# Two layers on one core: gate, up and branch-gate units with both token parts in one 512-column product

## The chip, the core and the metric

The kernel runs on one core of one Trainium2 chip. The metric is the device time of one execution in microseconds. Engines are called PE (matrix products; its weight loads are shown apart), DVE (vector), ACT (scalar), POOL (GpSimd) and SP (here the queue of the weight transfers).

## The reference, cut to what matters

A batch of 256 tokens of width 1024 goes through two layers, all in float32. Cut to the parts that the change touches:

```python
# first layer
n = rmsnorm(h, norm_mix_pre); proj = n @ w_in
gates = sigmoid(proj[..., o2:]).reshape(b, s, 3, d)       # 3 x 1024 columns: 12 "gate" units
merged = gates[0]*y_pool + gates[1]*y_sb + gates[2]*y_x   # three branches
h = h + rmsnorm(merged @ w_out, norm_mix_post)
n2 = rmsnorm(h, norm_ffn_pre)
gu = n2 @ w_ffn_in                                        # 2 x 2816 columns: 11 "g" and 11 "u" units
ff = (silu(gu[..., :2816]) * gu[..., 2816:]) @ w_ffn_out  # 11 "down" units
h = h + rmsnorm(ff, norm_ffn_post)
# second layer
n = rms_norm(h, g_mix); qa, ka, va, qb, kb, vb, qi, ki, wi, ga, gb = split(n @ w_in_2)
mixed = sigmoid(ga) * (o_a @ w_proj_a) + sigmoid(gb) * (o_b @ w_proj_b)   # ga, gb: 8 "gate2" units
h = h + mixed @ w_out_2
h = h + hier_moe(rms_norm(h, g_ffn), ...)                 # 32 experts, 2 per token
out = rms_norm(h, g_final)
```

The attention of both layers (stick-breaking and memory heads in the first; causal heads and heads over 64 selected tokens in the second) is computed between the gate units.

## The kernel before

**Units.** Each weight matrix is cut into units of 8 KB per partition: 8 chunks of 128 rows by 256 columns (256 rows by 1024 columns for "down", 4 or 2 chunks for "merge"). For exactness near float32 every unit is split in two parts that PE takes at its fast rate: ACT rounds the weights to a high part `w_hi` (L1076, in the loop L1086), DVE subtracts to get the low part `w_lo` (L1334, L1344). This is called a split. The activations are split too (`x_hi`, `x_lo`, or `o_hi`, `o_lo`). A product is then three: high by high, high by low and low by high (`three`, L682 to L684). Form B has the weights as the stationary operand, 128 columns of them, and 256 tokens as the moving one; a unit has two halves `nb` of 128 weight columns and 8 chunks `c`, so 16 pairs of three products of 256 columns, and both halves fill one PSUM bank of 512.

**The order.** It is written out by `step_plan`: every engine walks the same list of steps and issues what is its own part of each. At the step of unit u, ACT and DVE first split unit u+2 (ACT mostly one earlier, behind its copy); SP loads a unit when the one three before has been split (ring of three slots). In the first layer's gate stage a "heads" step follows every second gate unit, in the second layer's every one. It holds, for up to six heads at different stages, products on PE, exponentials on ACT and the softmax arithmetic on DVE. Engines run their queues strictly in this order.

**Banks.** Dense units alternate between the banks 0 and 1 (`bank_of`), so PE waits before unit u for the copy of unit u-2 (`bank_before`, `wait_out`). A gate or gate2 unit is copied whole by one ACT instruction of 128x512 (L1113). In the feed-forward loop g has bank 0 and u bank 1; "down" accumulates in banks 4 to 7. DVE reads g from PSUM and scales it (L1526), ACT applies silu (L1264), DVE reads and scales u (L1530), multiplies (L1533) and splits the result (L1539, L1541). `row(n)` turns the inverse norms into a row, for the feed-forward part in bank 2.

**The end.** Behind the dense part come the routing and the 32 experts. Their 6 MB of float32 weights each are streamed by SP; the first expert loads wait for `merged_ready`, `lo_ready` and `unit_done`.

Of the kernel before, what the change touches and what calls it, by code (L numbers as in the profile page):

```python
# [165 lines left out]
BY_VECTOR = ("merge", "u", "out", "out2")  # L166

# [90 lines left out]
def layers_kernel(nc, a, table, windows, out):  # L258
# [25 lines left out]
    x_hi = put("x_hi", [P, KC, T], F32R)  # L284
    x_lo = put("x_lo", [P, KC, T], F32R)
# [117 lines left out]
    for u, x in enumerate(units):  # L403
        if x["form"] == "F":
            continue
        bank = {"g": 0, "u": 1}.get(x["name"], turn % 2)
        turn = bank + 1
        bank_of[u], bank_before[u] = bank, last_in.get(bank)
        last_in[bank] = u
# [25 lines left out]
    half_ready, sig_ready = sem("minus_half_ready"), sem("gate_sigmoid")  # L435
    row_kept, gate2_scaled = sem("row_kept"), sem("gate2_scaled")
# [35 lines left out]
    def outs(u, vector):  # L472

        return sum((x["name"] in BY_VECTOR) == vector for x in units[:u + 1] if x["form"] != "F")

    def wait_out(eng, u):

        if units[u]["name"] in BY_VECTOR:
            eng.wait_ge(out_dve, outs(u, True))
        else:  # L480
            eng.wait_ge(out_act, outs(u, False))
# [195 lines left out]
    def _(pe):  # L677
# [8 lines left out]
        def unit(u):  # L686
            x = units[u]
            kc, cols, s = x["kc"], x["cols"], u % 3
            hi = w_hi[:, s, 0:kc * cols].rearrange("p (c n) -> p c n", c=kc)
            lo = w_lo[:, s, 0:kc * cols].rearrange("p (c n) -> p c n", c=kc)  # L690
            pe.wait_ge(lo_ready, u + 1)
            if x["form"] == "F":
                return down(x["i"], hi, lo)
            if bank_before[u] is not None:
                wait_out(pe, bank_before[u])
            part_ready = None
            if u in after_norm:
                n = after_norm.index(u)
                part_ready = lambda c: pe.wait_ge(x_ready, 4 * n + c // 2 + 1)
            elif u in (out0, out20):  # L700
                n = 4 if u == out20 else 0
                part_ready = lambda c: pe.wait_ge(merged_ready, n + c // 2 + 1)
            dense(x, bank_of[u], hi, lo, part_ready).then_inc(unit_done, 1)

        def dense(x, bank, hi, lo, part_ready=None):
# [4 lines left out]
            if x["form"] == "A":  # L710
                for tb in range(TB):
                    for c in range(kc):
                        if part_ready and tb == 0 and c % 2 == 0:
                            part_ready(c)
                        tok = slice(P * tb, P * tb + P)
                        last = three(ps[:, bank, cols * tb:cols * tb + cols], a_hi[:, o + c, tok],
                                     a_lo[:, o + c, tok], hi[:, c, :], lo[:, c, :], c == 0, c == kc - 1)
            elif x["form"] == "B":
# [30 lines left out]
        def triple(i):  # L749

            for j in range(3):
                x, s = units[S2 + j], (S2 + j) % 3
                pe.wait_ge(lo_ready, i * 3 + (S2 - 3 + j + 1))
                shape = dict(c=x["kc"])
                hi = w_hi[:, s, :].rearrange("p (c n) -> p c n", **shape)
                lo = w_lo[:, s, :].rearrange("p (c n) -> p c n", **shape)
                if j == 2:
                    down(i - 1, hi, lo)
                    continue
                if j == 0:  # L760
# [3 lines left out]
                dense(x, j, hi, lo).then_inc(unit_done, 1)  # L764
# [3 lines left out]
        def row(n):  # L768

            pe.wait_ge(root_done, norm_event[n] + 1)  # L770
            for tb in range(TB):
                scale = stat[:, norm_event[n], 6 + tb:7 + tb].to_broadcast([P, P])
                last = mm(ps[:, 6 if n < 2 else 2, P * tb:P * tb + P], scale, ident, start=True, stop=True)
# [269 lines left out]
    def _(act):  # L1043
# [47 lines left out]
        def evacuate(u):  # L1091
# [82 lines left out]
        for step, *arg in plan:  # L1174
# [33 lines left out]
            elif step == "unit":  # L1208
# [52 lines left out]
            elif step == "ffn":  # L1261
                def gate(i):
                    act.wait_ge(gate_out, i + 1)
                    fn(silu_g[:, :], silu_g[:, :], ACT.Silu).then_inc(out_act, 1)  # L1264

                def triple(i):
                    for j in range(3):
                        split_ffn(i, j)
                        if j == 0:
                            gate(i)  # L1270

                for j in range(2):
                    split(G0 + j + 2)
                    if j == 0:
                        gate(0)
# [38 lines left out]
    def _(dve):  # L1314
# [45 lines left out]
        def take_row(n):  # L1360

            dve.wait_ge(row_done, n + 1)
            ins = v.tensor_copy(rstd_row[:, :], ps[:, 6 if n < 2 else 2, 0:T])
# [157 lines left out]
        def ffn():  # L1521
            def gate(i, done):
# [3 lines left out]
                v.tensor_tensor(halves(silu_g[:, :]), halves(ps[:, 0, :]), row_twice, ALU.mult).then_inc(gate_out, 1)  # L1526

            def up(i, done):
                dve.wait_ge(unit_done, done)
                v.tensor_tensor(halves(act_f[:, :]), halves(ps[:, 1, :]), row_twice, ALU.mult).then_inc(out_dve, 1)  # L1530
                dve.wait_ge(out_dve, i + (outs(G0 - 1, True) + 1))
                dve.wait_ge(out_act, i + (outs(G0 - 1, False) + 1))
# [34 lines left out]
        for step, *arg in plan:  # L1567
# [40 lines left out]
            elif step == "unit":  # L1608
# [5 lines left out]
                if units[u]["name"] == "merge":  # L1614
# [244 lines left out]
```

## Time and profile before

| | us |
|---|---|
| median of 3 runs | 1150.59 (1150.2 to 1153.31) |
| profiled execution | 1149.9 |
| its span | 1148.1 |
| mean granted clock of PE | 0.938 of full |
| DVE, ACT busy | 528.4, 359.9 |
| gate stage, first layer | about 89 to 174 |
| feed-forward part | about 249 to 438 |
| gate stage, second layer | about 547 to 610 |
| experts | from about 685 |

The span runs from the first to the last instruction of the profiled execution; the execution's own time has 1.8 us more around it. Matrix products overlap in the records: each has its own time, but the next one starts before it ends, so the distance between starts tells the rate. An engine's idle time costs something only where another engine then waits for it.

### The profile page before, as it was taken

Reading aid. Unit: us, or ns where it says so; the run is one execution under the profiler, and the core shown is the slowest. Engines: PE = TensorE matmul, PEld = TensorE weight load, DVE = VectorE, ACT = ScalarE, POOL = GpSimd, SP = SyncE. Lnnn points to the kernel's source line nnn. Section 1 sums busy time; section 2 is a strip of 40 time slices with the busy share of each in tenths; the row PEclk is TensorE's granted clock in tenths of the full one; section 3 lists DMA queues with packets and bytes.
Section 4 is the critical chain, followed back from the end, with each engine's and each line's share of the span. In section 5 each row is a group of like instructions: output and inputs, shape, how many; then the busy total and the mean of one; then the engine's idle time right before and its main releaser. Section 6 shows DMA issues by size and latency. Waiting matters only on the chain.

```text
span 1148.1 us, 23491 instructions
## 1 busy us (share of the span) xinstructions
PE 949.9 (83%) x10355; PEld 839.9 (73%) x10355; DVE 528.4 (46%) x859; ACT 359.9 (31%) x541; POOL 46.3 (4%) x43
## 2 busy tenths in 40 slices
PE   5999999889999997999999877757675767576654
PEld 5999998889999996899988866645454545454542
DVE  4545766756655656778876641212121212121212
ACT  4444555454333335343656421010100010001011
POOL 0100001300000000000110200000000000000000
PEclk9999999899999999999999979998889698889897
DMA  9754423646555553445434977999999999999993
GB/s 333 228 184 138 152 69 111 230 135 214 183 180 186 183 176 119 154 144 181 148 132 158 346 318 288 404 428 427 428 429 429 428 429 429 428 429 429 429 427 140
DMA packets 109521, 310.02 MB, mean 270 GB/s; under 512 B 5685, under 2 KB 92409, under 8 KB 96665
## 3 DMA queue, kind: packets, MB, share of 16 engines
q1 hardware_dynamic: 107712, 304.66, 69.6%
q0 software_dynamic: 1008, 4.20, 1.0%
q8 instruction: 43, 0.70, 0.3%
q10 hardware_dynamic: 744, 0.35, 0.1%
q14 instruction: 14, 0.11, 0.0%
HBM read 308.14 MB, written 1.05 MB: 269 GB/s over the span
## 4 chain that ended last, share of the span: by engine, by line
PE 53%; issue 41%; DVE 3%; ACT 1%; POOL 1%; DMA 0%; ACTq 0%; POOLq 0%; DVEq 0%
PE ps L682 16%; PE ps L683 16%; PE ps L684 16%; PE ps L937 1%; DVE w_lo L1334 1%; PE ps L848 1%; PE ps L836 0%; PE ps L780 0%; DMA rows<-in_g_mix 0%; PE ps L826 0%; PE ps L815 0%; PE ps L814 0%; DVE h L1424 0%; POOL stat L628 0%; ACT junk L1194 0%
## 5 line engine op out<-in xcount | busy, mean ns | idle before, releaser
L682 PE MATMUL ps<-x_hi,w_hi 128*128 128x256 f32 x928 | 266.6, 287 | 0.0
L683 PE MATMUL ps<-x_lo,w_hi 128*128 128x256 f32 x928 | 262.7, 283 | 0.0
L684 PE MATMUL ps<-x_hi,w_lo 128*128 128x256 f32 x928 | 262.7, 283 | 0.0
L1334 DVE TENSOR_TENSOR w_lo<-arena,w_hi 128x2048 fp32r<-128x2048 f32 (+3 forms) x83 | 166.3, 2006 | 53.5 <-ACT w_hi L1076 53.0
L1011 PE MATMUL ps<-arena,xg 128*32 128x128 f32 x3968 | 133.4, 295 | 59.4 <-DMA arena<-in_w 52.3
L682 PEld LDWEIGHTS ps<-x_hi,w_hi 128*128 128x128 f32 x928 | 177.2, 191 | 5.4 <-issue 4.3
L683 PEld LDWEIGHTS ps<-x_lo,w_hi 128*128 128x128 f32 x928 | 177.3, 191 | 1.6 <-issue 1.0
L684 PEld LDWEIGHTS ps<-x_hi,w_lo 128*128 128x128 f32 x928 | 177.2, 191 | 0.2
L1011 PEld LDWEIGHTS ps<-arena,xg 128*32 128x32 f32 x3968 | 120.1, 119 | 76.0 <-DMA arena<-in_w 63.6
L1076 ACT ACTIVATE w_hi<-arena 128x2048 fp32r<-128x2048 f32 (+3 forms) x83 | 138.4, 1670 | 37.7 <-PE ps L684 27.9
L1021 PE MATMUL ps<-arena,hid_T 128*32 128x256 f32 x992 | 72.0, 439 | 55.4 <-DMA arena<-in_w 35.7
L1021 PEld LDWEIGHTS ps<-arena,hid_T 128*32 128x32 f32 x992 | 33.7, 122 | 84.6 <-issue 42.9
L1794 DVE TENSOR_TENSOR hid<-silu_e,ps 128x128 f32<-128x128 f32 x32 | 11.9, 371 | 181.4 <-ACT silu_e L1297 181.4
L682 PE MATMUL ps<-w_hi,x_hi 128*128 128x256 f32 x256 | 77.4, 303 | 12.2 <-DVE w_lo L1334 11.5
L987 PEld LDWEIGHTS ps<-one_hot,n 128*128 128x128 f32 x256 | 61.8, 336 | 25.1 <-DVE one_hot L1780 23.8
L987 PE MATMUL ps<-one_hot,n 128*128 128x128 f32 x256 | 63.3, 425 | 19.2 <-DVE one_hot L1780 19.2
L683 PE MATMUL ps<-w_lo,x_hi 128*128 128x256 f32 x256 | 75.2, 294 | 0.0
L684 PE MATMUL ps<-w_hi,x_lo 128*128 128x256 f32 x256 | 75.1, 293 | 0.0
L1802 DVE COPY y_quad<-ps 32x256 f32<-32x256 f32 x64 | 27.2, 424 | 98.7 <-PE ps L1021 97.7
L1344 DVE TENSOR_TENSOR w_lo<-arena,w_hi 128x2048 fp32r<-128x2048 f32 x24 | 55.0, 2292 | 31.2 <-ACT w_hi L1086 31.2
L682 PEld LDWEIGHTS ps<-w_hi,x_hi 128*128 128x128 f32 x256 | 52.1, 203 | 14.6 <-DVE w_lo L1334 12.2
L1297 ACT ACTIVATE silu_e<-ps 128x128 f32<-128x128 f32 x32 | 8.9, 277 | 171.4 <-PE ps L1011 171.4
(272 smaller groups left out, 1291.9 us busy)
## 6 DMA issues: line engine op xcount, KB each, us to landing
arena<-in_w SPq DMA_DIRECT2D x90, 2048.0 KB, 23.3
arena<-in_w_in SPq DMA_DIRECT2D x43, 1024.0 KB, 5.3
arena<-in_w_ffn_in SPq DMA_DIRECT2D x22, 1024.0 KB, 5.1
arena<-in_w_ffn_out SPq DMA_DIRECT2D x11, 1024.0 KB, 4.9
arena<-in_w_out SPq DMA_DIRECT2D x8, 1024.0 KB, 6.1
arena<-in_w SPq DMA_DIRECT2D x6, 1024.0 KB, 9.3
third_w<-in_w SPq DMA_DIRECT2D x3, 2048.0 KB, 12.8
arena<-in_w_mem_kv SPq DMA_DIRECT2D x2, 1024.0 KB, 5.9
```

Source lines behind the costliest of these rows:

```text
L682: mm(dst, l_hi, r_hi, start=start, stop=False)
L683: mm(dst, l_hi, r_lo, start=False, stop=False)
L684: return mm(dst, l_lo, r_hi, start=False, stop=stop)
L848: mm(o[:, 0:T], v[:, 0, :], r[:, 0:T], start=True, stop=False)
L987: last = mm(ps[:, 2 + c // 4, P * (c % 4):P * (c % 4) + P], n3[:, tb, c:D:KC], one_hot[:, tb, :], start=tb == 0, stop=tb == 1)
L1011: last = mm(ps[SLOTS * g:SLOTS * g + SLOTS, 4 + e % 2, P * n:P * n + P], xg[:, c, SLOTS * e:SLOTS * e + SLOTS], places[n][:, c, P * g:P * ...
L1021: last = mm(ps[SLOTS * g:SLOTS * g + SLOTS, 7, 0:UC], hid_T[:, SLOTS * b:SLOTS * b + SLOTS], places[2][:, b, UC * g:UC * g + UC], start=b ...
L1076: fn(w_hi[:, u % 3, 0:n], ring[:, u % 3, 0:n], ACT.Copy).then_inc(hi_ready, 1)
L1334: v.tensor_tensor(w_lo[:, u % 3, 0:n], ring[:, u % 3, 0:n], w_hi[:, u % 3, 0:n].bitcast(F32), ALU.subtract).then_inc(lo_ready, 1)
L1344: v.tensor_tensor(w_lo[:, s, :], ring[:, s, :], w_hi[:, s, :].bitcast(F32), ALU.subtract)\
L1794: v.tensor_tensor(hid[:, :].rearrange("p (b i) -> p i b", b=4), silu_e[:, :].rearrange("p (i b) -> p i b", b=4), ps[:, 4 + e % 2, P:2 * P] ...
L1802: v.tensor_copy(y_quad[SLOTS * e:SLOTS * e + SLOTS, UC * g:UC * g + UC], ps[SLOTS * g:SLOTS * g + SLOTS, 7, 0:UC]).then_inc(e_yD, 1)
```

## The change

`x_hi` and `x_lo` become one tensor `x_both`, so that one product with the stationary `w_hi` can have both token parts as a moving operand of 2 x 256 columns. It writes a whole bank: high by high in its first half, high by low in its second. The third product, `w_lo` by `x_hi`, is added to the second half. A pair of half and chunk has two products in place of three, and each half `nb` of a unit has a bank of its own. The two halves of a bank must be summed on the way out: ACT copies the second half (the cross terms), DVE adds the first from PSUM. It is done for gate, gate2, g and u; the other units stay.

gate and gate2 units take banks 0 and 1, each unit both. PE waits ahead of each half for the sum of the same half of the unit before (`half_out`), ACT and DVE take the first half while PE works on the second. g has banks 0 and 1, u 2 and 3; the row of the feed-forward norm moves to bank 6.

```diff
+BY_HALF = ("gate", "gate2")
+FFN_BANKS = {"g": (0, 1), "u": (2, 3)}
...
-    x_hi = put("x_hi", [P, KC, T], F32R)
-    x_lo = put("x_lo", [P, KC, T], F32R)
+    x_both = put("x_both", [P, 2, KC, T], F32R)
+    x_hi, x_lo = x_both[:, 0, :, :], x_both[:, 1, :, :]
...
+        if x["name"] in BY_HALF:
+            banks = (0, 1)
+        elif x["name"] in ("g", "u"):
+            banks = FFN_BANKS[x["name"]]
+        else:
+            banks = (turn % 2,)
+            turn += 1
...
+        def both_products(bank, hi, lo, nb, part_ready=None):
+
+            for c in range(KC):
+                if part_ready and nb == 0 and c % 2 == 0:
+                    part_ready(c)
+                col = slice(P * nb, P * nb + P)
+                mm(ps[:, bank, :].rearrange("p (a b) -> p a b", a=2), hi[:, c, col], x_both[:, :, c, :],
+                   start=c == 0, stop=False)
+                last = mm(ps[:, bank, T:2 * T], lo[:, c, col], x_hi[:, c, :], start=False, stop=c == KC - 1)
+            return last
+
+        def gate_unit(u, hi, lo):
+
+            for nb, ended in ((0, half_done), (1, unit_done)):
+                if bank_before[u][nb] is not None:
+                    wait_out(pe, *bank_before[u][nb])
+                both_products(nb, hi, lo, nb).then_inc(ended, 1)
...
                 if j == 0:
-                    pe.wait_ge(gate_out, i)
+                    pe.wait_ge(gate_read, i)
...
-            elif name in ("gate", "gate2"):
-                dst = (gates if name == "gate" else gates2)[:, 2 * j:2 * j + 2, :]
-                fn(dst.rearrange("p a b -> p (a b)"), full, ACT.Copy).then_inc(out_act, 1)
...
+                elif units[u]["name"] in BY_HALF:
+                    g = gates if units[u]["name"] == "gate" else gates2
+                    for nb in range(2):
+                        if nb == 0:
+                            act.wait_ge(half_done, by_half.index(u) + 1)
+                        else:
+                            act.wait_ge(unit_done, u + 1)
+                        fn(g[:, 2 * units[u]["j"] + nb, :], ps[:, nb, T:2 * T], ACT.Copy).then_inc(half_cross, 1)
...
+                    fn(silu_g[:, :].rearrange("p (a b) -> p a b", a=2), ps[:, 0:2, T:2 * T], ACT.Copy)\
+                        .then_inc(gate_cross, 1)
...
+                def up(i, done):
+                    act.wait_ge(unit_done, done)
+                    if not (isinstance(i, int) and i == 0):
+                        act.wait_ge(act_ready, i)
+                    fn(act_f[:, :].rearrange("p (a b) -> p a b", a=2), ps[:, 2:4, T:2 * T], ACT.Copy)\
+                        .then_inc(up_cross, 1)
...
-                v.tensor_tensor(halves(silu_g[:, :]), halves(ps[:, 0, :]), row_twice, ALU.mult).then_inc(gate_out, 1)
+                dve.wait_ge(gate_cross, i + 1)
+                v.tensor_tensor(halves(silu_g[:, :]), halves(silu_g[:, :]), ps[:, 0:2, 0:T], ALU.add)\
+                    .then_inc(gate_read, 1)
+                dve.wait_ge(gate_read, i + 1)
+                v.tensor_tensor(halves(silu_g[:, :]), halves(silu_g[:, :]), row_twice, ALU.mult).then_inc(gate_out, 1)
...
-                v.tensor_tensor(halves(act_f[:, :]), halves(ps[:, 1, :]), row_twice, ALU.mult).then_inc(out_dve, 1)
+                dve.wait_ge(up_cross, i + 1)
+                v.tensor_tensor(halves(act_f[:, :]), halves(act_f[:, :]), ps[:, 2:4, 0:T], ALU.add).then_inc(out_dve, 1)
                 dve.wait_ge(out_dve, i + (outs(G0 - 1, True) + 1))
+                v.tensor_tensor(halves(act_f[:, :]), halves(act_f[:, :]), row_twice, ALU.mult).then_inc(up_scaled, 1)
...
+                if units[u]["name"] in BY_HALF:
+                    g = gates if units[u]["name"] == "gate" else gates2
+                    for nb in range(2):
+                        part = g[:, 2 * units[u]["j"] + nb, :]
+                        dve.wait_ge(half_cross, 2 * by_half.index(u) + nb + 1)
+                        v.tensor_tensor(part, part, ps[:, nb, 0:T], ALU.add).then_inc(half_out, 1)
```

On PE, at the second gate unit of the first layer, there stood (names are the program's tensors; L682 to L684 are `three`):

```order
L684 MATMUL ps<-x_hi,w_lo 128x256
L682 MATMUL ps<-x_hi,w_hi 128x256 [waits unit_out_act,w_lo_ready]
L683 MATMUL ps<-x_lo,w_hi 128x256
L684 MATMUL ps<-x_hi,w_lo 128x256
L682 MATMUL ps<-x_hi,w_hi 128x256
```

In its place there is now, with the handover between its two halves at the end (L729 and L731 are the two products of `both_products`):

```order
L731 MATMUL ps<-x_both,w_lo 128x256
L729 MATMUL ps<-x_both,w_hi 128x512 [waits gate_half_out,w_lo_ready]
L731 MATMUL ps<-x_both,w_lo 128x256
L729 MATMUL ps<-x_both,w_hi 128x512
...
L731 MATMUL ps<-x_both,w_lo 128x256
L729 MATMUL ps<-x_both,w_hi 128x512 [waits gate_half_out]
L731 MATMUL ps<-x_both,w_lo 128x256
```

Three products have become two, and the wait for ACT's copy of the unit two before has become two waits, each for DVE's sum of the same half of the unit directly before.

On DVE, in the first layer's gate stage, from the last softmax work of one heads step to the next heads step, there stood:

```order
L1476 SCALAR_TENSOR_TENSOR head_prob_74<-ps,head_score_72 128x384
L1477 TENSOR_TENSOR head_expo_76<-ps,head_prob_74 128x384
L1478 TENSOR_TENSOR head_prob_74<-head_prob_74,tab 128x384
L1334 TENSOR_TENSOR w_lo<-arena,w_hi 128x2048 x2
L1457 TENSOR_TENSOR head_expo_75<-head_expo_75,ps 128x384
```

and now:

```order
L1536 SCALAR_TENSOR_TENSOR head_prob_73<-ps,head_score_71 128x384
L1537 TENSOR_TENSOR head_expo_75<-ps,head_prob_73 128x384
L1538 TENSOR_TENSOR head_prob_73<-head_prob_73,tab 128x384
L1394 TENSOR_TENSOR w_lo<-arena,w_hi 128x2048
L1686 TENSOR_TENSOR gates<-gates,ps 128x256 x2
L1394 TENSOR_TENSOR w_lo<-arena,w_hi 128x2048
L1686 TENSOR_TENSOR gates<-gates,ps 128x256 x2
L1517 TENSOR_TENSOR head_expo_74<-head_expo_74,ps 128x384
```

The two sums of each gate unit stand behind the split of the unit two ahead, and the first of them behind all work of the heads step before.

## Rows read from the trace of the kernel before

In the order of time the columns are start and duration in us, engine, line, operation, output and inputs, and in brackets the idle time before it with its releaser. In a row of a stretch they are its bounds and length, then the busy time (and the instructions) of PE, PE's weight loads, DVE, ACT and POOL, the granted TensorE clock as a share of full speed, the DMA engines' busy share and the GB/s.

**Rows 1.** The page's first part, busy time of the engines.

```profile
PE 949.9 (83%) x10355; PEld 839.9 (73%) x10355; DVE 528.4 (46%) x859; ACT 359.9 (31%) x541; POOL 46.3 (4%) x43
```

**Rows 2.** Busy time of the engines in four stretches.

```profile
50.00:200.00 150.00, 149.27 (x1211) 142.92 (x1210) 93.07 (x125) 78.19 (x110) 2.97 (x2) 1.00 0.42 131
250.00:430.00 180.00, 180.00 (x1290) 170.57 (x1289) 107.50 (x89) 69.50 (x48) 0.72 (x1) 1.00 0.54 179
460.00:600.00 140.00, 140.00 (x1114) 127.93 (x1113) 110.12 (x228) 67.96 (x110) 9.57 (x6) 1.00 0.47 148
750.00:1148.00 398.00, 256.08 (x4472) 191.03 (x4461) 73.97 (x171) 35.15 (x97) 0.69 (x1) 0.86 0.96 408
```

**Rows 3.** Order of time, PE: products of g and u, then down.

```profile
294.76 0.28 PE L682 MATMUL ps<-x_hi,w_hi 128*128 128x256 f32 x1
...
306.04 0.19 PEld L684 LDWEIGHTS ps<-x_hi,w_lo 128*128 128x128 f32 x1
306.16 0.28 PE L684 MATMUL ps<-x_hi,w_lo 128*128 128x256 f32 x1
306.28 0.40 PE L682 MATMUL ps<-w_hi,o_hi 128*128 128x512 f32 x1
...
311.52 0.39 PE L684 MATMUL ps<-w_hi,o_lo 128*128 128x512 f32 x1
```

**Rows 4.** Order of time, DVE and ACT in that turn of the loop.

```profile
300.72 0.69 DVE L1526 TENSOR_TENSOR silu_g<-ps,rstd_row 128x512 f32<-128x512 f32 x1 [1.43 <-PE ps L684]
...
301.98 1.90 ACT L1086 ACTIVATE w_hi<-arena 128x2048 fp32r<-128x2048 f32 x1
```

**Rows 5.** Order of time around two units of the first layer's gates.

```profile
131.81 0.39 PE L682 MATMUL ps<-x_hi,w_hi 128*128 128x256 f32 x1
...
137.01 2.28 DVE L1334 TENSOR_TENSOR w_lo<-arena,w_hi 128x2048 fp32r<-128x2048 f32 x1
...
137.87 0.60 ACT L1113 ACTIVATE gates<-ps 128x512 f32<-128x512 f32 x1 [2.71 <-PE ps L684]
...
147.13 0.39 PE L682 MATMUL ps<-x_hi,w_hi 128*128 128x256 f32 x1
```

**Rows 6.** Order of time at another pair, and DVE at the last one.

```profile
102.18 0.39 PE L682 MATMUL ps<-x_hi,w_hi 128*128 128x256 f32 x1
...
108.66 2.29 DVE L1334 TENSOR_TENSOR w_lo<-arena,w_hi 128x2048 fp32r<-128x2048 f32 x1
...
168.91 1.22 DVE L1334 TENSOR_TENSOR w_lo<-arena,w_hi 128x1024 fp32r<-128x1024 f32 x1
```

**Rows 7.** Order of time in the second layer's gates.

```profile
550.55 2.29 DVE L1334 TENSOR_TENSOR w_lo<-arena,w_hi 128x2048 fp32r<-128x2048 f32 x1 [1.66 <-ACT w_hi L1076]
552.76 0.28 DVE L1685 MAX8 best<-work 128x8 f32<-128x128 f32 x1
...
560.20 2.29 DVE L1334 TENSOR_TENSOR w_lo<-arena,w_hi 128x2048 fp32r<-128x2048 f32 x1
...
561.68 0.39 PE L682 MATMUL ps<-x_hi,w_hi 128*128 128x256 f32 x1
...
570.19 0.29 DVE L1445 CUSTOM_DVE_ANT_0 head_score<-ps,tab 128x128 f32<-128x128 f32 x1 [0.43 <-PE ps L815]
...
576.97 0.42 DVE L1467 CAST o_hi<-ps 128x256 fp32r<-128x256 f32 x1 [0.52 <-PE ps L853]
...
578.59 0.29 DVE L1445 CUSTOM_DVE_ANT_0 head_score<-ps,tab 128x128 f32<-128x128 f32 x1 [0.74 <-PE ps L815]
```

**Rows 8.** Stretches with pauses of PE and behind them.

```profile
211.58:214.75 3.17, 0.00 (x0) 0.00 (x0) 3.14 (x3) 0.29 (x1) 3.09 (x2) 0.81 0.82 260
214.75:220.40 5.65, 5.64 (x26) 5.65 (x27) 4.40 (x3) 4.23 (x3) 1.08 (x1) 0.50 0.57 188
430.80:438.00 7.20, 5.70 (x24) 4.43 (x24) 3.51 (x4) 2.07 (x2) 0.00 (x0) 1.00 0.50 152
643.60:647.00 3.40, 3.40 (x16) 3.40 (x17) 2.66 (x3) 3.40 (x3) 0.00 (x0) 0.50 1.01 376
```

More of the change, by code:

```diff
@@ L405, in layers_kernel @@
             continue
[L406 to L409, printed above, removed]
+        if x["name"] in BY_HALF:
[5 more added lines that the diff above has]
+            turn += 1
+        bank_of[u], bank_before[u] = banks[0], [last_in.get(bank) for bank in banks]
+        for i, bank in enumerate(banks):
+            last_in[bank] = (u, i)
+    by_half = [u for u, x in enumerate(units) if x["name"] in BY_HALF]
     rope_of = {u: r for r, u in enumerate(u for u, x in enumerate(units) if x["name"] in ROPED)}
@@ L472, in outs, with wait_out @@
     def outs(u, vector):
-        return sum((x["name"] in BY_VECTOR) == vector for x in units[:u + 1] if x["form"] != "F")
-    def wait_out(eng, u):
-        if units[u]["name"] in BY_VECTOR:
+        return sum((x["name"] in BY_VECTOR) == vector for x in units[:u + 1]
+                   if x["form"] != "F" and x["name"] not in BY_HALF)
+    def wait_out(eng, u, half=1):
+        if units[u]["name"] in BY_HALF:
+            eng.wait_ge(half_out, 2 * by_half.index(u) + half + 1)
+        elif units[u]["name"] in BY_VECTOR:
             eng.wait_ge(out_dve, outs(u, True))
@@ L693, in unit @@
                 return down(x["i"], hi, lo)
-            if bank_before[u] is not None:
-                wait_out(pe, bank_before[u])
+            if x["name"] in BY_HALF:
+                return gate_unit(u, hi, lo)
+            for before in bank_before[u]:
+                if before is not None:
+                    wait_out(pe, *before)
             part_ready = None
@@ L760, in triple @@
                 if j == 0:
[L761 removed]
+                    pe.wait_ge(gate_read, i)
                 else:
                     pe.wait_ge(out_dve, i + outs(G0 - 1, True))
[L764 removed]
+                dense(x, 2 * j, hi, lo).then_inc(unit_done, 1)
         after_norm = (first["p"], first["mk"], first["g"], first["kiwi"])
@@ L772, in row @@
                 scale = stat[:, norm_event[n], 6 + tb:7 + tb].to_broadcast([P, P])
-                last = mm(ps[:, 6 if n < 2 else 2, P * tb:P * tb + P], scale, ident, start=True, stop=True)
+                last = mm(ps[:, 6 if n < 3 else 2, P * tb:P * tb + P], scale, ident, start=True, stop=True)
             last.then_inc(row_done, 1)
@@ L1269, in triple @@
                         if j == 0:
-                            gate(i)
+                            gate(i, i * 3 + (S2 - 3 + 1))
+                        elif j == 1:
+                            up(i, i * 3 + (S2 - 3 + 2))
                 for j in range(2):
@@ L1274, in _ @@
                     if j == 0:
-                        gate(0)
+                        gate(0, G0 + 1)
+                    else:
+                        up(0, G0 + 2)
                 ffn_loop(act, triple)
@@ L1613, in _ @@
                 used = u + 1
-                if units[u]["name"] == "merge":
+                if units[u]["name"] in BY_HALF:
+                    g = gates if units[u]["name"] == "gate" else gates2
+                    for nb in range(2):
+                        part = g[:, 2 * units[u]["j"] + nb, :]
+                        dve.wait_ge(half_cross, 2 * by_half.index(u) + nb + 1)
+                        v.tensor_tensor(part, part, ps[:, nb, 0:T], ALU.add).then_inc(half_out, 1)
+                elif units[u]["name"] == "merge":
                     dve.wait_ge(unit_done, u + 1)
```

13 lines of the change are left out of this document (11 added, 2 removed).

## The prediction

> **What bounds the kernel now.** I read the page's first part, then the table of stretches, then the order of time. PE is busy for 949.9 us, far ahead of DVE's 528.4 [rows 1]. The stretches [rows 2] sharpen it: from 50 to 200, 250 to 430 and 460 to 600 us PE is busy for 149.3 of 150, 180 of 180 and 140 of 140 us at full granted clock, DVE for 93, 107 and 110. These are the first layer's branch gates, the feed-forward loop and the second layer's branch gates; there each microsecond that PE saves or waits reaches the end of the dense part. From 750 us DMA is at 0.96 and PE at two thirds: the tail streams expert weights. Its loads wait for counters of the dense part (`merged_ready`, `lo_ready`, `unit_done` in the sync block), so it starts as much earlier or later. What decides is PE's handover from one gate unit to the next, and there it matters where DVE is in its queue, not how busy it is.
>
> **What is removed.** A 256-column unit of form B has 16 pairs of half and chunk with three products each. In the order of time [rows 3] the first product of a g and a u unit starts at 294.76, the last, the 96th, at 306.16: 11.40 / 95 = 120.0 ns from start to start. The 24 products of 512 columns behind them start from 306.28 to 311.52: 5.24 / 23 = 227.8 ns. (The 0.28 and 0.40 us in those rows are one product's own time, which overlaps its neighbours'.) Two products of 256 cost 240.0, one of 512 costs 227.8: 12.2 ns saved. 12 + 8 branch gates, 11 g and 11 u are 42 units, 672 pairs: 672 x 12.2 ns = **-8.2 us**, or 0.195 per unit, from 5.76 to 5.56. Bounds: the moving operand now has two runs of 256, which no row has. If they cost as two products, 0. If all that 120.0 has beyond 256 columns at 2.4 GHz (106.7) goes, 13.3 ns, -8.9. A loss isn't excluded; I allow one more 12.2 ns for the second run, +8.2. I take -8.2, the value of the nearest rows.
> The Trainium skill ("TensorE: Matmul & The Clock Gate", section "Back-to-back issue gap") has a rule against this: a product at full clock takes its columns over 2.4 GHz plus 2.5 ns, so that merging saves 2.5 ns, 1.7 us in all. The trace disagrees: it has 120.0 where the rule has 109.2.
>
> **What is added in the feed-forward loop.** ACT copies the cross half of g and of u (0.60 us each, as its copy of 128x512 [rows 5]), DVE gets two adds of 128x512 (0.69 each). The longest new chain of a turn [rows 4]: g has ended by 300.72; copy 0.60, add 0.69, scale 0.69, silu as long as a copy, 0.60, then ACT's high part 1.90 and DVE's low part 2.29 [rows 7] for the next g. That is 300.72 + 6.8 = 307.5, and the next g starts behind the last down product, at 311.52 + 0.23. 4.2 us are left. So the time that DVE and ACT have before PE comes round hides it: 0. With that cover gone it would be up to 1.3 us in each of 11 turns, 14 us.
>
> **What is added at the first layer's gates: a wait.** Before, units alternated between two banks and ACT had a whole unit's time to empty one. Now a unit fills both, half by half, and PE starts the next one when DVE has added this one's first half: within the 2.8 us of the second half. On DVE that add stands behind the split of the unit two ahead, and this behind all softmax work of the last heads step. Take the two units from 131.81 [rows 5]. The first ends at 131.81 + 0.10 (a slower first product) + 5.56 = 137.47. DVE comes out of the head work at 137.01; what follows a split starts 2.21 later (550.55 and 552.76 [rows 7]); the add takes 0.42, like DVE's 128x256 read of PSUM at 576.97 [rows 7]; and PE's weight load, 0.19 [rows 3], comes ahead of the product. ACT isn't the limit: its copy at 137.87 came after 2.71 us idle [rows 5], so it was free at 135.16, and even 0.60 for a half is in time. The next unit starts at 137.01 + 2.21 + 0.42 + 0.19 = 139.83: **PE stands for 2.35 us**. Queued behind are that unit and the next heads step, for whose products DVE and ACT wait in turn, so it isn't made up. At the pair from 102.18 DVE is free at 108.66 [rows 6], by the same sum 3.6. The pattern, a split that starts 4.4 to 6.5 us behind the pair's first product, stands at six pairs in all; the other four give 1.5 (the first pair), 2.7, 2.35 and, with a split of half the columns at 168.91 (1.22) [rows 6], 2.4. Six pairs: **+14.9 us**. Behind a pair's second unit PE has 147.13 - 131.81 - 2 x 5.76 = 3.8 us of head products, which hide ACT's copy and DVE's add, 1.0: nothing. The add's bounds, 0.28 (DVE on 128x128 [rows 7]) and 0.60 (ACT on 128x512 [rows 5]), move the seven waits by 1 us down or up.
>
> **And at the second layer's.** Here each unit has 2.4 us of head products behind it, which hide the adds. But at the first unit [rows 7] DVE ran from 552.76 without a real pause through top-k, select and the softmax of two heads to the split at 560.20; PE began the third unit at 561.68. The first unit now ends at 553.0, ACT's copy and DVE's second add near 554.0: everything starts 1.2 us later, the split at 561.4, and the third unit at 561.4 + 2.21 + 0.42 + 0.19 = 564.2, 2.5 later. With the 0.4 that two units had saved, **+2.9 us** of waiting. A turn takes 8.40 us before (570.19 to 578.59), 8.2 now; DVE was idle for 0.52 and 0.74 in it [rows 7], so worked for 7.14, and gets 0.84 more: 7.98. That just fits. If it misses by 0.4 in six turns, +2.4.
>
> **The clock.** Two pauses show what a stall can set off [rows 8]: after 3.17 us without a product, 26 products took 5.65 us with the granted clock at 0.50, the lower level of 1.2 GHz; from 643.60, behind a pause too, 16 took 3.40. At 120 ns these are 3.1 and 1.9, so a fall costs 1.5 to 2.5 us. The stretch from 430.8 to 438.0, with 1.5 us of it idle, stayed at 1.00. My stalls last 1.5 to 3.6. I count one fall, at the longest: **+1.9**.
>
> **Sum.** The profiled execution took 1149.9 us (span 1148.1), 0.7 less than the median of the runs. 1149.9 - 8.2 + 14.9 + 2.9 + 1.9 = 1161.4 against its own time, 1162 against the median of 1150.59.
>
> **Rivals.**
> (1) The saving prevails: DVE gets to the half banks in time, and -8.2 is left, 1142.4. For it: DVE is idle a third of the gate stage [rows 2]. Against: at all six pairs it is in head work just when PE needs it. It decides from DVE being free 3 us earlier.
> (2) The clock falls at nearly all stalls: seven at 1.9 are 13, 11 more than counted, 1173. For: the pause of 3.2 us did it. Against: five of seven stalls are shorter than 2.8 us, and 1.5 idle did nothing. The Trainium skill ("TensorE: Matmul & The Clock Gate", Part 1) states that an idling array falls to half clock and gets the full one back under sustained work; the trace agrees, 0.50 behind both pauses.
> (3) The merged product saves nothing, its cost going with columns and runs: 1170. Against: 227.8 against 240.0. The Trainium skill's 2.5 ns lies near it; by that the time would be 1168.
> (4) The delay is taken up further on. PE waits 3.17 us at 211.58 anyway [rows 8], and the tail is on DMA. If the tail took it all, 1150.6: no change. Against: that wait hangs on the merges and so on PE, and the tail's loads wait for the dense part's counters.
>
> **Chances.** Forecast 0.53, (2) 0.12, (3) 0.12, (1) 0.11, (4) 0.12. No change is within 0.3%, 1147.1 to 1154.0, about what a measurement of this kernel can tell. (1) is faster, (4) the same, the rest slower: 0.11, 0.12, 0.77. The forecast's own range is 1156 to 1168 (stalls off by 3, none to three falls). For 8 in 10 I leave out (1) and what of (2) lies above 1172, and reach down into (4): 1152 to 1172.
>
> **What would show it.** The merged product at 228 ns from start to start and no wait of PE in the feed-forward loop, which gets 4.3 us shorter (22 units x 0.195). In the waits, PE on DVE's add of gates: seven longer than 1 us, 17.8 in sum, the longest 3.6; six at the second unit behind a heads step, one at the third unit of the second layer's gates. One clock fall more in the dense part. The tail as long as before. I am wrong if PE goes through the gate units without pauses, or if a merged product takes 240 ns or more.

## Result, and the profile after

The changed kernel took 1170.93 us in the median of 4 runs (1165.63 to 1171.28), the kernel before beside it 1151.55 (4 runs): ratio 1.0156, 95% interval 1.0127 to 1.0184. That is slower, as forecast, and inside the range of 1152 to 1172, but 9 us above the 1162 of the likeliest case. The profiled execution took 1171.1 us. From the page after, the engines' busy time and the two groups of the new products (busy, mean ns, idle time before them and what ended it):

```profile
PE 956.8 (82%) x9683; PEld 811.5 (69%) x9683; DVE 555.6 (48%) x921; ACT 374.0 (32%) x583; POOL 44.5 (4%) x43
...
L729 PE MATMUL ps<-x_both,w_hi 128*128 128x512 f32 x672 | 245.3, 407 | 14.0 <-DVE gates L1686 14.0
L731 PE MATMUL ps<-x_both,w_lo 128*128 128x256 f32 x672 | 191.0, 284 | 0.0
```

PE has 672 instructions fewer than in [rows 1] and is busy longer, because part of its time runs at the lower clock. The stretches of [rows 2] after the change:

```profile
50.00:200.00 150.00, 136.65 (x872) 119.75 (x871) 87.17 (x129) 68.31 (x105) 0.00 (x0) 0.95 0.36 116
250.00:430.00 180.00, 174.96 (x948) 150.48 (x948) 122.81 (x123) 83.35 (x82) 1.97 (x3) 0.99 0.54 178
460.00:600.00 140.00, 137.31 (x997) 121.95 (x996) 107.37 (x208) 68.26 (x105) 5.86 (x5) 0.98 0.43 140
750.00:1169.00 419.00, 274.55 (x4774) 207.36 (x4773) 76.46 (x178) 37.09 (x102) 0.69 (x1) 0.85 0.95 405
```

The first layer's gates lost PE 12.6 us of busy time (149.27 to 136.65), and the granted clock there fell from 1.00 to 0.95. (The 5 idle us in the second row lie between 257.5 and 265.4, ahead of the loop, whose first product has moved from 248.77 to 265.83.) The waits name one releaser, DVE's add of a first gate half; total, times, longest:

```profile
PE ps L729 <- DVE gates L1686: 14.0, 7, 3.1
```

Seven times, as forecast: six in the first layer, one at the third unit of the second layer's gates. The worst pause and the one behind it, in the order of time:

```profile
107.35 0.37 ACT L1262 ACTIVATE gates<-ps 128x256 f32<-128x256 f32 x1
...
109.30 2.29 DVE L1394 TENSOR_TENSOR w_lo<-arena,w_hi 128x2048 fp32r<-128x2048 f32 x1
111.50 0.75 DVE L1686 TENSOR_TENSOR gates<-gates,ps 128x256 f32<-128x256 f32 x2
112.06 0.76 PE L729 MATMUL ps<-x_both,w_hi 128*128 128x512 f32 x1 [3.11 <-DVE gates L1686]
...
128.47 2.29 DVE L1394 TENSOR_TENSOR w_lo<-arena,w_hi 128x2048 fp32r<-128x2048 f32 x1
130.68 0.75 DVE L1686 TENSOR_TENSOR gates<-gates,ps 128x256 f32<-128x256 f32 x2
131.24 0.47 PE L729 MATMUL ps<-x_both,w_hi 128*128 128x512 f32 x1 [2.19 <-DVE gates L1686]
```

ACT had copied the first half at 107.7; its sum waited for DVE's head work and then for a split of 2.2 us, and PE for the sum. What the pauses do to the clock is in the units behind them (columns as in [rows 8]; a unit takes 5.5 us at full clock):

```profile
112.06:120.31 8.25, 8.25 (x32) 7.09 (x33) 2.81 (x3) 0.38 (x1) 0.00 (x0) 0.64 0.77 256
131.24:138.31 7.07, 7.07 (x31) 6.14 (x32) 2.80 (x3) 0.41 (x2) 0.00 (x0) 0.76 0.93 296
150.10:155.61 5.51, 5.51 (x32) 4.81 (x32) 2.82 (x3) 0.46 (x2) 0.00 (x0) 1.00 0.86 284
167.39:172.90 5.51, 5.51 (x32) 4.82 (x32) 2.90 (x3) 0.56 (x2) 0.00 (x0) 1.00 0.59 193
184.89:191.98 7.09, 7.09 (x31) 6.11 (x32) 1.74 (x3) 0.38 (x1) 0.00 (x0) 0.76 0.48 148
```

Three of these five ran partly at half clock: 2.74 + 1.56 + 1.58 = 5.9 us beyond 5.51.

The pause in the second layer, from the second unit's last product to the third unit's first, before and after:

```profile
559.91 0.28 PE L684 MATMUL ps<-x_hi,w_lo 128*128 128x256 f32 x1
...
561.68 0.39 PE L682 MATMUL ps<-x_hi,w_hi 128*128 128x256 f32 x1
```

```profile
576.53 0.28 PE L731 MATMUL ps<-x_both,w_lo 128*128 128x256 f32 x1
...
580.31 0.47 PE L729 MATMUL ps<-x_both,w_hi 128*128 128x512 f32 x1 [1.21 <-DVE gates L1686]
```

The distance, with head products in it, went from 1.77 to 3.78 us.

### The profile page after: what moved, and what is told of

It reads as the page before. It is cut to its first block, busy times and chain, and to the rows that moved or that the text cites. A ratio compares the mean times of both kernels' runs of the same rounds, so it can differ in the third digit from the quotient of the medians.

```text
span 1169.3 us, 22282 instructions
## 1 busy us (share of the span) xinstructions
PE 956.8 (82%) x9683; PEld 811.5 (69%) x9683; DVE 555.6 (48%) x921; ACT 374.0 (32%) x583; POOL 44.5 (4%) x43
## 4 chain that ended last, share of the span: by engine, by line
PE 48%; issue 41%; DVE 6%; ACT 3%; POOL 1%; DMA 0%; ACTq 0%; POOLq 0%; DVEq 0%
PE ps L729 12%; PE ps L697 9%; PE ps L699 8%; PE ps L698 8%; PE ps L731 6%; DVE w_lo L1394 2%; PE ps L976 1%; PE ps L887 1%; ACT head_prob L1196 1%; PE ps L819 0%; ACT w_hi L1115 0%; PE ps L875 0%; DMA rows<-in_g_mix 0%; DVE head_expo L1537 0%; DVE head_prob L1538 0%
## 5 line engine op out<-in xcount | busy, mean ns | idle before, releaser
L729 PE MATMUL ps<-x_both,w_hi 128*128 128x512 f32 x672 | 245.3, 407 | 14.0 <-DVE gates L1686 14.0
L731 PE MATMUL ps<-x_both,w_lo 128*128 128x256 f32 x672 | 191.0, 284 | 0.0
L729 PEld LDWEIGHTS ps<-x_both,w_hi 128*128 128x128 f32 x672 | 129.1, 192 | 49.7 <-DVE w_lo L1394 16.2
L731 PEld LDWEIGHTS ps<-x_both,w_lo 128*128 128x128 f32 x672 | 129.7, 193 | 0.4
L697 PE MATMUL ps<-w_hi,x_both 128*128 128x256 f32 x256 | 77.6, 303 | 12.2 <-DVE w_lo L1394 11.5
L1026 PE MATMUL ps<-one_hot,n 128*128 128x128 f32 x256 | 63.3, 425 | 19.2 <-DVE one_hot L1853 19.2
L697 PE MATMUL ps<-x_both,w_hi 128*128 128x256 f32 (+1 forms) x256 | 75.6, 295 | 0.0
L699 PE MATMUL ps<-w_hi,x_both 128*128 128x256 f32 x256 | 75.3, 294 | 0.0
L698 PE MATMUL ps<-w_lo,x_both 128*128 128x256 f32 x256 | 75.3, 294 | 0.0
L699 PE MATMUL ps<-x_both,w_lo 128*128 128x256 f32 (+1 forms) x256 | 73.1, 286 | 0.0
L698 PE MATMUL ps<-x_both,w_hi 128*128 128x256 f32 (+1 forms) x256 | 73.1, 286 | 0.0
```

The lines of the kernel that those rows point to most:

```text
L697: mm(dst, l_hi, r_hi, start=start, stop=False)
L698: mm(dst, l_hi, r_lo, start=False, stop=False)
L699: return mm(dst, l_lo, r_hi, start=False, stop=stop)
L729: mm(ps[:, bank, :].rearrange("p (a b) -> p a b", a=2), hi[:, c, col], x_both[:, :, c, :], start=c == 0, stop=False)
L731: last = mm(ps[:, bank, T:2 * T], lo[:, c, col], x_hi[:, c, :], start=False, stop=c == KC - 1)
L1026: last = mm(ps[:, 2 + c // 4, P * (c % 4):P * (c % 4) + P], n3[:, tb, c:D:KC], one_hot[:, tb, :], start=tb == 0, stop=tb == 1)
```

## Experiments

I read off the traces, beside the time, the gate stage (from the first gate product to the first merge product; before 89.53 to 177.25), the distance from one down unit's start to the next in the loop, and the total and number of PE's waits for DVE's gate sums. "Before" ran beside every group of runs, with medians from 1150.9 to 1151.6. The ratio isn't the quotient of the two medians (for the changed kernel that is 1.0168); where a reading hangs on the difference, the text gives both.

| kernel | median, us | ratio to before (95%) | gate stage | turn of loop | waits |
|---|---|---|---|---|---|
| before | 1151.1 | | 87.72 | 16.98 | none |
| changed | 1170.93 | 1.0156 (1.0127 to 1.0184) | 105.91 | 16.79 | 14.0, 7 |
| ffn_only | 1148.48 | 0.9982 (0.9970 to 0.9993) | as before | 16.79 | none |
| ffn_again | 1148.80 | 0.9990 (0.9976 to 1.0004) | as before | 16.79 | none |
| gates_only | 1168.32 | 1.0148 (1.0119 to 1.0177) | 104.78 | 16.98 | 13.9, 7 |
| unmerged | 1171.46 | 1.0182 (1.0160 to 1.0204) | 105.60 | 16.98 | 13.3, 7 |
| no_wait | 1148.08 | 0.9972 (0.9960 to 0.9984) | 86.29 | 16.79 | none |
| add_first | 1150.84 | 0.9997 (0.9982 to 1.0012) | 88.55 | 16.79 | 1.8, 2 |
| filled | 1163.32 | 1.0107 (1.0086 to 1.0127) | 99.88 | 16.79 | 2.5, 2 |
| one_run | 1169.71 | 1.0155 (1.0128 to 1.0183) | 105.89 | 16.79 | 13.9, 7 |
| ffn_grouped | 1146.61 | 0.9962 (0.9949 to 0.9975) | as before | 16.61 | none |
| ffn_gate2 | 1148.08 | 0.9977 (0.9963 to 0.9990) | as before | 16.79 | none |
| all_grouped | 1148.07 | 0.9980 (0.9964 to 0.9997) | 88.70 | 16.61 | 1.9, 2 |
| two_passes | 1152.34 | 1.0015 (1.0004 to 1.0026) | as before | 16.98 | none |

### Which part costs: ffn_only and gates_only

```diff
# ffn_only
-BY_HALF = ("gate", "gate2")
+BY_HALF = ()                      # gate units as in the kernel before
# gates_only
-FFN_BANKS = {"g": (0, 1), "u": (2, 3)}
+FFN_BANKS = {"g": (0,), "u": (1,)}   # g, u, their reads and dense() as before
```

> Only g and u units have the merged product; gate and gate2 units are as before. Theory (from the trace of the changed kernel: its feed-forward loop took 173.13 us where it was 175.42, so 0.10 us per unit): the loop gives 2.3 us and nothing else moves, 1151.5 - 2.2 = 1149.3. Rival, the size of my forecast (12.2 ns per pair, 0.195 us per unit): 1147.2. Rival, the tail swallows what the dense part gains: 1151.5. In the trace no wait of PE in the loop and as many stretches at half clock as before.

> Only gate and gate2 units have the merged product and the two half banks; g and u are as before. If the whole loss comes from the gate units: the changed kernel plus the loop's gain, 1170.9 + 2.2 = 1173.1. Rival, the loss comes partly from the loop or from what lies behind it (new copies and adds on ACT and DVE): clearly under 1170.9, the more so the more of it is there. The pauses of PE before every second gate unit stand in the trace as in the changed kernel, 1.5 to 3.3 us.

ffn_only gained 2.6 us (2.1 by the ratio); its 1148.48 lies between the expected 1149.3 and the rival's 1147.2, and the turn of 16.79, 0.094 us less per unit, speaks for the smaller saving. The new copies and adds of the loop cost nothing: PE waits once in it, 1.34 us for DVE ahead of the last down unit, and the kernel before has the same wait. gates_only lost 17.3.

By its time gates_only missed: 1173.1 was expected, and 1168.3, 2.6 us under the changed kernel, is what its rival asked for. The trace speaks against the rival. The loop, from its first g product to its last down product, takes 188.67 us in gates_only, 188.65 before and 186.23 in the changed kernel, so the loop does give 2.4 back. What made gates_only shorter all the same stands elsewhere: its gate stage begins 1.1 us earlier and is 1.1 shorter (the clock fall behind the second pause cost 1.6 us and not 2.7), the last dense stretch is 1.3 and the tail 1.4 shorter. So the loss is the gate units', and the loop gives a small gain back.

### Is it the wait for DVE: no_wait

```diff
-v.tensor_tensor(part, part, ps[:, nb, 0:T], ALU.add)
+v.tensor_tensor(part, part, part, ALU.add)
# PE, ahead of a half bank last filled by a gate unit:
-pe.wait_ge(half_out, ...)          # DVE's add
+pe.wait_ge(half_cross, ...)        # ACT's copy
```

> Merged products as in the changed kernel, but DVE's add of a gate half reads SBUF in both operands instead of PSUM (so the gates lack their first partial sum), and PE waits for ACT's copy of the half alone. DVE does as much work as before at the same place. Theory: the wait for DVE's add was the cause of the pauses and they of the extra stretches at half clock, so both go and only the saving is left: 1151.5 - 4.5 = 1147. Rival, ACT's copies come as late as DVE's adds: pauses of 1 to 3 us stay and the time is 1160 or more. Rival, the clock falls for another reason (the merged product's pattern of work): no pauses, but half-clock stretches stay and the time is near 1153.

It took 1148.08, 1147 was expected. (Its gates are wrong, as the first partial sum is left out; DVE's and PE's work is as long.) First product of the gate stage and first of the merges, of the changed kernel and then of no_wait:

```profile
89.17 0.58 PE L729 MATMUL ps<-x_both,w_hi 128*128 128x512 f32 x1
...
195.08 0.39 PE L697 MATMUL ps<-o_hi,w_hi 128*128 128x256 f32 x1
```

```profile
89.36 0.58 PE L729 MATMUL ps<-x_both,w_hi 128*128 128x512 f32 x1
...
175.65 0.39 PE L697 MATMUL ps<-o_hi,w_hi 128*128 128x256 f32 x1
```

105.91 against 86.29 us, and the stage is 1.43 shorter than before: 0.12 for each of its 12 units. PE never waits for ACT's copies, and with the pauses the half clock in that stage is gone too.

### Is it the place in DVE's queue: add_first

```diff
-if not ending:
+if not ending and units[u]["name"] not in BY_HALF:
     split(u + 2)
 ...
 for nb in range(2):
     ...                                             # DVE's add of half nb
+    if nb == 0:
+        split(u + 2)
```

> The changed kernel with one instruction moved: at a gate unit DVE adds the first half ahead of the split of the unit two ahead, instead of behind it. Theory (PE waits because that add stands behind a split of 2.2 us behind the heads step): each pause gets 2.2 us shorter, so five of six first-layer pauses fall to 0 to 0.2 and the longest to 1.1; the second layer's shrinks too. With the three clock falls gone and the saving of 4.5 us: 1148 to 1151. Rival, the split is then late for PE two units on (its w_lo is the one that is waited for): pauses move to the weight wait and the time stays above 1160.

Moving the split behind the first add takes back 20 us: 1150.84, no change against before. DVE at a gate unit of add_first, and its waits:

```profile
125.85 0.42 DVE L1686 TENSOR_TENSOR gates<-gates,ps 128x256 f32<-128x256 f32 x1 [1.08 <-ACT gates L1262]
126.19 2.28 DVE L1394 TENSOR_TENSOR w_lo<-arena,w_hi 128x2048 fp32r<-128x2048 f32 x1
128.62 0.42 DVE L1686 TENSOR_TENSOR gates<-gates,ps 128x256 f32<-128x256 f32 x1
```

```profile
PE ps L729 <- DVE gates L1686: 1.8, 2, 0.9
```

The sum now stands at once behind the copy and the split behind it, and that split is not late for anyone. Two pauses of about 1 us are left where DVE comes out of its head work last, at the second and at the sixth place. One was expected; at the sixth the split has half the columns (1.22 us), so moving it gave only that much. In the second layer PE stood for 1.64 us (558.78 to 560.42) ahead of the head products before the third unit, against 0.91 before (559.91 to 560.82).

### What is the clock's part: filled

```diff
+i = by_half.index(u)
+if i in (3, 5, 7, 9, 11):
+    pe.wait_ge(*((pool_out, 1) if i == 3 else (expo_ready, i - 4)))
+    for _ in range(25 if i == 3 else 17):
+        mm(ps[:, 6, 0:T], hi[:, 0, 0:P], x_hi[:, 0, :], start=True, stop=True)
```

> The changed kernel with 25 (at the second pause) or 17 (at the third to sixth) unneeded products of 256 columns issued into a bank that nobody reads while PE would wait; they last 3.0 and 2.0 us, less than the pause. PE is busy instead of idle, and the wait is as long as it was. Theory (three of the six pauses are followed by half clock, which costs 5.9 us): no half clock behind these pauses, first-layer gate stage 5 to 6 us shorter, 1165. Rival, the slow stretches come from something else, such as waits in the units behind: the time stays at 1171. Rival, the fillers delay PE: above 1171.

The units behind the second, third and sixth pause of filled:

```profile
110.98:116.52 5.54, 5.54 (x31) 4.85 (x32) 2.90 (x3) 0.39 (x1) 0.00 (x0) 1.00 0.87 273
127.35:132.89 5.54, 5.54 (x32) 4.85 (x32) 2.90 (x3) 0.52 (x2) 0.00 (x0) 1.00 0.87 272
179.42:185.06 5.64, 5.64 (x33) 4.89 (x32) 1.83 (x3) 0.38 (x1) 0.00 (x0) 1.00 0.59 186
```

Full clock in all, with the pauses nearly as long as in the changed kernel (107.68 to 110.98 is 3.30, there 3.39). The stage is 6.0 us shorter (105.91 to 99.88), the kernel 7.6 by the medians and 5.6 by the ratios. Products that compute nothing made it faster, which shows that the half clock was the pauses' doing and its price about 6 us; the other 12.2 us over the 87.72 of before are the pauses less the saving.

### What the merged product gives: unmerged and one_run

```diff
# unmerged
-mm(ps[:, bank, :] as 2 x T, hi, x_both[:, :, c, :], start=c == 0, stop=False)
+mm(ps[:, bank, 0:T], hi, x_hi[:, c, :], start=c == 0, stop=False)
+mm(ps[:, bank, T:2 * T], hi, x_lo[:, c, :], start=False, stop=False)
# one_run
-x_both = put("x_both", [P, 2, KC, T], F32R)
+x_both = put("x_both", [P, KC, 2, T], F32R)
```

> The changed kernel with all its half banks, copies, adds and waits, but each 512-column product issued as two of 256 columns. It gives the price of the merged product alone. By the traces' 7 ns a pair: 672 x 7 = 4.7 us, less what disappears at six first-layer units whose time stands ahead of a stall, 1170.9 + 4 = 1175. By my forecast's 12.2 ns: 1178. If the merged product saves nothing: 1170.9. The loop then takes 175.4 us again.

> The changed kernel with the token parts laid out so that the 512 moving columns are one run in memory instead of two runs of 256, 8 KB apart. Theory one: a pair takes 350 to 352 ns where 347.6 were forecast because the second run costs something: then the loop gets shorter by 176 pairs x 2 x 3.5 ns = 1.2 us or more, 1169.3. Theory two: the cost lies in the change between widths or in the weight load, and the layout is without effect: 1170.9.

Time alone doesn't decide here: unmerged is 0.5 us slower than the changed kernel by the medians (1171.46), where 4 were expected, and 3 by the ratios, whose intervals overlap. The trace does: a turn is 16.98 us in unmerged and 16.79 in the changed kernel, the loop 2.3 us longer. In the profiled executions this was in part hidden by stretches at half clock, which differ from execution to execution. The clock falls in the gates cost unmerged 4.5 us and not 5.9, and the second layer's first two units took 13.16 us at 0.85 in the profiled execution of the changed kernel, and 11.36 in that of unmerged:

```profile
464.99:476.35 11.36, 11.36 (x99) 10.65 (x98) 6.74 (x8) 7.41 (x10) 0.71 (x1) 1.00 0.26 82
```

The pauses themselves repeat, the falls behind them don't. Behind two of them of the same length, 2.23 us of distance, unmerged got half clock once:

```profile
148.18:155.37 7.19, 7.19 (x47) 7.19 (x48) 2.91 (x3) 0.66 (x2) 0.00 (x0) 0.76 0.69 219
167.16:172.87 5.71, 5.71 (x47) 5.71 (x48) 2.90 (x3) 0.66 (x2) 0.00 (x0) 1.00 0.55 184
```

one_run changed nothing in the loop. Its median, 1169.71, lies where theory one wanted it, but its runs go from 1165.66 to 1173.99, and the turn is the same. First down product of two turns running, before:

```profile
289.30 0.40 PE L682 MATMUL ps<-w_hi,o_hi 128*128 128x512 f32 x1
```

(the next is the 306.28 of [rows 3]: 16.98), then the changed kernel with its first pair, then one_run:

```profile
294.12 0.39 PE L729 MATMUL ps<-x_both,w_hi 128*128 128x512 f32 x1
294.35 0.28 PE L731 MATMUL ps<-x_both,w_lo 128*128 128x256 f32 x1
294.46 0.40 PE L729 MATMUL ps<-x_both,w_hi 128*128 128x512 f32 x1
...
305.41 0.40 PE L697 MATMUL ps<-w_hi,o_hi 128*128 128x512 f32 x1
...
322.21 0.40 PE L697 MATMUL ps<-w_hi,o_hi 128*128 128x512 f32 x1
```

```profile
305.75 0.40 PE L697 MATMUL ps<-w_hi,o_hi 128*128 128x512 f32 x1
...
322.55 0.40 PE L697 MATMUL ps<-w_hi,o_hi 128*128 128x512 f32 x1
```

The 32 pairs take 305.41 - 294.12 = 11.29 us, 0.353 each, where the 96 products before took 11.52, 0.360: 7 ns a pair. The two runs of the moving operand aren't the reason that it isn't 12.

### Where the rest of the saving went: ffn_grouped, two_passes, all_grouped

```diff
# ffn_grouped and all_grouped, in both_products
 for c in range(KC):
     mm(ps[:, bank, :] as 2 x T, hi, x_both[:, :, c, :], ...)
+for c in range(KC):
     last = mm(ps[:, bank, T:2 * T], lo, x_hi[:, c, :], ...)
# two_passes, the kernel before, g and u
 for c in range(kc):
     mm(out, hi, x_hi[:, c, :], ...)
     mm(out, hi, x_lo[:, c, :], ...)
+for c in range(kc):
     last = mm(out, lo, x_hi[:, c, :], ...)
```

ffn_grouped is ffn_only with this order, all_grouped is add_first with it.

> Merged products in g and u alone, as in the run ffn_only, but per half first the eight products of 512 columns and then the eight of 256, instead of alternating. Theory: in the changed kernel a pair took 0.353 us in the loop and not the 0.348 of my forecast, since a 256-column product starts 0.235 us behind a 512-column one while 512 behind 512 take 0.228; if the change between widths costs it, a half of eight pairs gets to 8 x 0.228 + 8 x 0.120 = 2.78 us from 2.82, the loop 44 x 0.04 = 1.7 us shorter than in ffn_only, 1146.8. Rival, the cost lies in the weight load or in the partial sum of the upper columns: the same distances in another order, no difference to ffn_only, 1148.5.

> The kernel before, in g and u units only another order of its 48 products of 256 columns: per half first the sixteen with the high weights, then the eight with the low ones, as in ffn_grouped but not merged. Theory: ffn_grouped gains by the merged product together with the lack of changes between 512 and 256 columns; the order alone gives nothing, 1151. Rival: the order alone gives the 2 us by which ffn_grouped lies below ffn_only, 1149, and the loop gets 1.7 us shorter.

> The changed kernel with both remedies in all 42 units: DVE's add of the first half ahead of the split, and per half eight products of 512 columns, then eight of 256. From add_first (1150.8) 42 x 0.08 us less, as the loop's units in ffn_grouped went from 5.64 to 5.56: 1147.4. Rival: the units ahead of a remaining pause give nothing (DVE sets the pace there), and ffn_grouped with its 1146.6 stays ahead. Rival for a gain over it: 20 more units at 0.18 us without pauses, 1143.

The loop of ffn_grouped (equal instructions in one row, with their count), then the down starts of two_passes:

```profile
293.59 1.98 PE L729 MATMUL ps<-x_both,w_hi 128*128 128x512 f32 x8
295.40 1.12 PE L732 MATMUL ps<-x_both,w_lo 128*128 128x256 f32 x8
296.36 2.00 PE L729 MATMUL ps<-x_both,w_hi 128*128 128x512 f32 x8
298.20 1.11 PE L732 MATMUL ps<-x_both,w_lo 128*128 128x256 f32 x8
...
304.74 0.40 PE L697 MATMUL ps<-w_hi,o_hi 128*128 128x512 f32 x1
```

```profile
287.65 0.40 PE L682 MATMUL ps<-w_hi,o_hi 128*128 128x512 f32 x1
...
304.63 0.40 PE L682 MATMUL ps<-w_hi,o_hi 128*128 128x512 f32 x1
```

A half takes 296.36 - 293.59 = 2.77 us, all 32 pairs 304.74 - 293.59 = 11.15, 0.348 each: what the forecast had counted. The same order without merging leaves the turn at 16.98. So in the loop the missing part of the saving was lost in the alternation of 512 and 256 columns. Whether that is the change of width, or the low weights' load coming behind each merged product, isn't told apart; the distances went from 0.235 and 0.118 us (means over the loop) to 0.230 and 0.119. ffn_grouped is the fastest kernel of the case, 4.3 us below before, as 22 x 0.183 us = 4.0 say it. two_passes' median lies 1.4 us above before with nothing in its turns to show for it; I leave that open. all_grouped, 1148.07, was expected at 1147.4 and isn't faster than ffn_grouped; the intervals of the two overlap. Its two pauses remain, and with them the gate stage is 1.0 longer than before. The grouped order gave nothing there: 88.70 us against add_first's 88.55, where 12 units at 0.08 would have made it 1.0 shorter. Why the order helps in the loop and not in these units isn't shown.

### The second layer's gates, and the gain once more: ffn_gate2 and ffn_again

```diff
# ffn_gate2: add_first with
-BY_HALF = ("gate", "gate2")
+BY_HALF = ("gate2",)               # the first layer's gates as before
# ffn_again: ffn_only unchanged
```

> Merged products in the loop and in the second layer's gate units, with DVE's add of the first half ahead of the split; the first layer's gates as before. In the run add_first the pause ahead of the third second-layer unit was still 1.64 us against 0.91 before, and a turn 0.08 us shorter: seven turns give 0.6, the pause takes 0.7. So no gain over ffn_only: 1148.5. Rival, the first layer's gates alone were at fault and these eight units give their full 0.1 us each: 1147.7, which only the trace can tell.

> The kernel of the run ffn_only once more, beside the other two on the same chip and with runs of the kernel before: 1148.5 and a ratio of 0.998 if the first result holds, 1.000 if it was the scatter of the runs (those of before went from 1148.0 to 1154.4).

As expected, no gain over ffn_only that a time could tell, 1148.08 and 1148.80; the trace has the same pause of 1.64 us (559.10 to 560.74) and turns 0.08 shorter. ffn_again's own interval reaches 1.0004. The two runs of this kernel give a gain of 2.6 and 2.1 us by the medians, 2.1 and 1.2 by the ratios; the second alone would not have settled it, and the turn is 16.79 in both.

## Why the prediction came out as it did

**Which engine waits for what: right, one size off.** Seven waits for DVE's add of a first half, at the forecast places. From last product to next, less 0.12, the six of the first layer are 1.45, 3.27, 2.35, 2.31, 2.20 and 2.19, in sum 13.8; forecast 1.5, 3.6, 2.7, 2.35, 2.35 and 2.4, 14.9. The one in the second layer added 2.0 (1.77 to 3.78), forecast 2.9. Together 15.8 where 17.8 were forecast. no_wait and add_first show the cause: the wait itself, and the split ahead of the add.

**The feed-forward loop hides its copies and adds: right.** PE waits for none of them, and ffn_only gains.

**The saving: mechanism right, size wrong.** "I take -8.2, the value of the nearest rows", 12.2 ns for each of 672 pairs. Measured: 7 ns a pair; and the unchanged 24 down products went from the 5.24 us of [rows 3] to 5.28 (305.41 to 310.69), so that a turn gives 0.185 us, 0.093 per unit (ffn_grouped has 5.24 again). With 0.12 in the first layer's gates that is about -4.3, and the loop got 2.3 us shorter instead of 4.3. The nearest rows were streams of one width; no row had a product of 512 followed by one of 256. The forecast's bounds held it (0 to -8.9), its value did not. The Trainium skill ("TensorE: Matmul & The Clock Gate", section "Back-to-back issue gap") gives N / 2.4 + 2.5 ns from product to product at full clock, N being the columns. By that, an estimate, each product that goes away saves 2.5 ns; the measured 7 ns lie between that and my 12.2, the grouped order's 11.4 (0.365 us over 32 pairs) near mine.

**The clock: wrong in number.** "I count one fall, at the longest: +1.9". In the first layer's gates there were three, +5.9, two of them behind pauses of 2.2 to 2.5 us. I had taken "1.5 idle did nothing" for all pauses short of 3. One row can't bear that: over the changed kernel, gates_only, unmerged and one_run, each with the same six pauses, the clock fell behind the 3.3 us one 4 times of 4, behind the 1.5 us one never, and behind those of 2.2 to 2.5 us 8 times of 16 (the third pause 4 times, the fourth once, the fifth never, the sixth 3 times). Three falls in the gates lie between my one and the seven of rival (2), and behind the second layer's pause there was none (the unit from 580.31 took 5.61 us at 1.00). The price was off too: 2.7 us behind the longest pause, 1.6 behind the others, where I had 1.9.

**The sum.** The profiled execution ended 21.2 us later: -4.3 saving, +13.8 and +2.0 pauses, +5.9 clock in the gates, +1.8 and +1.1 at half clock in two later stretches (the second layer's first two units, 11.37 to 13.16, and around 665, 12.28 to 13.35), and +2.0 in the tail, 22.3. The stage began 0.4 earlier and 0.8 were regained between the gates and the loop, which makes 21.1. The two later stretches and the tail aren't the change's doing as far as the runs tell: ffn_only, with no pause, has 13.06 us at those two units and two_passes, with nothing merged, 13.16, and the tail, from the last dense product on, took 476 to 482.5 us over all kernels, 479.0 before. Between the forecast of 1161.4 for this execution and its 1171.1 lie 3.9 for the saving and 4.0 for the clock in the gates, -2.0 for the pauses and -1.2 for the two small terms, and 4.9 for the later stretches and the tail. The median, 1170.93, lies above the forecast's own range of 1156 to 1168; that it fell into the wider one, up to 1172, owes to luck as well: pauses shorter than forecast made up for part of the errors. The run at 1165.63 had a mean granted clock of 0.933, the other three 0.917 to 0.924.

**Rivals.** (1) fails with the seven waits: DVE was not in time. (3) fails with the turn of 16.79 against unmerged's 16.98, though its 1170 is nearly the measured time, from the wrong cause. (2), 1173, is as near in time, but three stalls of seven were followed by half clock and not nearly all. (4) fails: the delay of 19.2 us at the end of the dense part is 21.2 at the end of the kernel.

## What to carry to other kernels

Before a buffer is handed over by another engine, read what stands ahead of the handover in that engine's queue at that moment; here one add behind a 2.2 us split cost 20 us, on an engine less than half busy, and moving it took them back. Price a saving for a product from rows with the same neighbours; products of one width together were the faster order in the loop here. Don't price a pause by its length alone: here the clock fell behind all four pauses of 3.3 us (1.5 to 2.7 us each) and behind half of the sixteen of 2.2 to 2.5 (1.5 to 1.6 each). Judge changes of a few us by the distances in the trace, since such stretches move the total by as much.

## What the runs showed of the hardware

- Unneeded products in five pauses, one of 3.3 us and four of 2.2 to 2.4, kept the granted clock at 1.00 and made the gate stage 6.0 us shorter (105.91 to 99.88).
- A pause alone doesn't decide: the same 2.2 us was followed by 0.76 and by 1.00 in one execution.
- In the feed-forward loop, alternating products of 512 and 256 columns, each with its weight load, took 0.353 us a pair, eight and eight 0.348, and three of 256 columns 0.360; in the first layer's gates eight and eight gave nothing over alternating (88.70 and 88.55 us); the layout of the moving operand, in one run or two, made no difference.
